# A ring of six pairs of weight units in place of seven, with the order of the units computed anew

## The diff under test

The constant `PAIRS` goes from 7 to 6.

```diff
-PAIRS = 7
+PAIRS = 6
 WOVEN = 3
 LAG, TILES = 3, 5
```

## The program it belongs to

```python
h = rms_norm(x, pre_norm_w)
z = h @ w_in                       # 2048 x 17488, all float32
o_ret = retention(rq, rk * HD ** -0.5, rv)            # 8 heads of 128
o_dsa = dsa_attention(aq, ak, av, iq, ik, iw, top_k)  # 8 heads, 128 keys chosen per query
y_mem = silu(mg) * memory_cross_attention(mq, mem, mem_norm_w, w_mem_kv)  # 4 heads of 256
merged = (sigmoid(g_ret) * (y_ret @ w_up_ret) + sigmoid(g_dsa) * (y_dsa @ w_up_dsa)
          + sigmoid(g_mem) * (y_mem @ w_up_mem))
out = x + rms_norm(merged @ w_o, post_norm_w)
```

## Baseline

| | before |
|---|---|
| time, median of 3 runs (lowest, highest) | 646.63 us (646.45, 646.91) |
| the profiled execution, its own time | 646.72 us |
| span of its slowest core (core 6) | 644.9 us |
| spans of all cores | 641.5 to 644.9 us |
| TensorE busy, matmuls (share of the span) | 587.5 us (91%) |
| VectorE, ScalarE, GpSimd busy | 163.9, 162.2, 23.6 us |
| moved by DMA | 210.12 MB, mean 326 GB/s |

### Its profile

The page is one execution under the profiler, slowest core; times in us unless marked ns, Lnnn a source line. Parts: engine busy times, 40 slices in busy tenths (PEclk is TensorE's granted clock), DMA queues, the critical chain, the costliest instruction groups (busy, mean ns, idle before and its releaser), DMA issues.

```text
span 644.9 us, 9884 instructions; the slowest of 8 cores (641.5 to 644.9 us)
## 1 busy us (share of the span) xinstructions
PE 587.5 (91%) x4112; PEld 349.6 (54%) x4112; DVE 163.9 (25%) x329; ACT 162.2 (25%) x377; POOL 23.6 (4%) x31
## 2 busy tenths in 40 slices
PE   4678999999999999999999999999998999966684
PEld 2125677676766756545666576666665567411121
DVE  2030331322221237311782330001232510211002
ACT  1101454333442422222111311113444222000010
POOL 1000300000000000000000000000000000000000
PEclk9979999999999999999999999999999999999988
DMA  8999999999999999999999999999999999999992
GB/s 242 331 338 330 333 335 338 324 333 335 341 325 334 335 329 331 333 333 338 333 333 336 328 333 339 327 338 337 333 337 340 327 341 333 333 338 338 338 338 88
DMA packets 29565, 210.12 MB, mean 326 GB/s; under 512 B 3409, under 2 KB 3537, under 8 KB 4305
## 3 DMA queue, kind: packets, MB, share of 16 engines
q1 hardware_dynamic: 29522, 209.50, 97.0%
HBM read 208.96 MB, written 0.52 MB: 325 GB/s over the span
## 4 chain that ended last, share of the span: by engine, by line
PE 66%; DMA 26%; DVE 4%; SPq 1%; ACT 1%; issue 1%; DVEq 0%; ACTq 0%
PE ps L992 26%; DMA raw<-stream 22%; PE ps L1149 7%; PE ps L1012 5%; PE ps L1128 4%; DMA ik_raw<-ikw 4%; PE ps L1074 3%; PE ps L1129 3%; PE ps L1130 3%; PE ps L1075 2%; PE ps L1076 2%; PE ps L1026 2%; PE ps L1040 1%; PE ps L1080 1%; PE ps L1123 1%; PE ps L1070 1%
## 5 line engine op out<-in xcount | busy, mean ns | idle before, releaser
L992 PE MATMUL ps<-raw,own 128*64 128x512 f32 x832 | 202.0, 613 | 10.1 <-DMA raw<-stream 10.1
L992 PEld LDWEIGHTS ps<-raw,own 128*64 128x64 f32 x832 | 54.0, 139 | 97.2 <-issue 76.8
L848 ACT ACTIVATE ut<-ps,nw 128x512 f32<-128x512 f32 (+1 forms) x48 | 29.5, 615 | 141.0 <-PE ps L1123 115.7
L1440 DVE SCALAR_TENSOR_TENSOR tr<-ps,nw,tr 128x384 fp32r<-128x384 f32 (+1 forms) x48 | 27.5, 573 | 139.9 <-ACT tr L831 139.8
L1012 PEld LDWEIGHTS ps<-raw,q 128*64 128x64 f32 x768 | 43.2, 137 | 23.2 <-issue 22.4
L1012 PE MATMUL ps<-raw,q 128*64 128x128 f32 x768 | 51.3, 275 | 2.5 <-DVE tr L1440 1.4
L1149 PE MATMUL ps<-raw,ut 128*64 128x128 f32 x768 | 52.3, 279 | 0.0
L815 ACT ACTIVATE kz<-ps 128x512 f32<-128x512 f32 (+1 forms) x48 | 25.3, 527 | 106.3 <-PE ps L1012 106.2
L1128 PE MATMUL ps<-pt_hi,xh 128*128 128x512 f32 (+1 forms) x128 | 46.2, 361 | 0.7 <-DVE mark L1534 0.7
L992 PE MATMUL ps<-raw,m_own 128*64 128x512 f32 x128 | 33.8, 661 | 12.2 <-DMA raw<-stream 12.0
L1149 PEld LDWEIGHTS ps<-raw,ut 128*64 128x64 f32 x768 | 41.1, 137 | 6.3 <-issue 0.6
(11 more groups left out here) (201 smaller groups left out, 623.4 us busy)
## 6 DMA issues: line engine op xcount, KB each, us to landing
raw<-stream SPq DMA_DIRECT2D x197, 1024.0 KB, 15.4
raw<-stream SPq DMA_DIRECT2D x2, 512.0 KB, 16.8
ik_raw<-ikw SPq DMA_DIRECT2D x1, 640.0 KB, 25.1
x_again<-own_rows SPq DMA_DIRECT2D x1, 512.0 KB, 3.3
out<-o_rows SPq DMA_DIRECT2D x2, 256.0 KB, 2.2
cst<-consts SPq DMA_DIRECT2D x1, 130.0 KB, 4.6
nw<-norms SPq DMA_DIRECT2D x1, 20.0 KB, 3.3
post_row<-post_w SPq DMA_DIRECT2D x1, 8.0 KB
```

What stands on the lines that cost most here:

```text
L848: nc.scalar.activation(dst, src, ACT.Copy, scale=nw[:, col:col + 1]).then_inc(u_ready, 1)
L992: ins = mm(ps[T * par:T * par + T, GROUP_BANKS[p], :], rows[:, k, :], w[:, GC * par:GC * par + GC], start=k == 0, stop=k == units_of(name) ...
L1440: V.scalar_tensor_tensor(out=lo, in0=ps[:, keys_bank(n), 0 if m == M else P:columns(m)], scalar=nw[:, col:col + 1], in1=hi.bitcast(F32), o ...
```

## On the chip

New time over old: 1.0058, so slower.

| | before | after |
|---|---|---|
| time, median (lowest, highest), 4 runs each | 646.77 us (646.45, 647.19) | 650.39 us (649.76, 651.53) |
| ratio to before, 95% interval | | 1.0058 (1.004 to 1.0075) |
| the profiled execution, its own time | 646.72 us | 650.79 us |
| spans of the cores | 641.5 to 644.9 us | 644.1 to 649.0 us |
| TensorE busy | 587.5 us | 583.9 us |

The change costs 3.6 us. In some executions of any kernel here the cores of one die or of both show a lower granted clock and take some per cent longer; the ratios leave those executions out. The page after has these lines for those of the earlier trace rows: the queue of fetches, and the fetches of weights with the median time from issue to landing.

A forecast was written before the change was run, and what follows sets the result against it. The weight stream was taken to bound the kernel: 627 us for 209.5 MB, first fetch at 2 us, some 11 us of work after the last landing. The change summed to 0, giving 646.9 us, between 645.7 and 650.5.

The forecast's parts named there:

- The stream bounds the kernel, and its bytes don't change: Whole span: the weight stream, queue busy for 97.0%, moves 209.50 MB; 209.5 MB cost 627 us, and the change removes none.
- Each fetch is issued one pair later at the same order: Issues into the ring: a slot must be free one earlier, so each fetch is issued about 3.14 us later.
- What is queued at the tightest point: In 130:250 us: least landing time 9.2 us, 2.9 pairs, becomes 6.1 us, 1.9 pairs; the queue doesn't run dry.
- The cost of a fetch beside its bytes: Each fetch in the stream: a pair was priced by its bytes alone, 1.049 MB / 334 GB/s = 3.14 us.
- Landings stay where they were: Whole stream: with two pairs still queued at the worst point, landings don't move; sum 0, perhaps some tenths of a microsecond.
- Slots of kept pairs as the way to a slower kernel: Slower case, chance 0.28: late-freed kept slots drain the queue by half a microsecond or so at eight to ten places, 651 us.
- The new order of the units costs nothing: TensorE: projection units woven in sooner, same number of products; idle time at the end stays behind the stream, no cost.

## Afterwards

### Why the prediction was wrong

The forecast was no difference, 646.9 us between 645.7 and 650.5. The measured 650.39 us is inside that range, at its upper edge, but the kernel became slower by 0.58% (0.4 to 0.75%), clear of the noise, which had been given 0.28.

- **The stream bounds the kernel, and its bytes don't change: right.** 209.50 MB before and after, and the queue busy for 97.0% of both spans.
- **Each fetch is issued one pair later at the same order: right.** The issue that waits for the same kept pair of x came at 94.8 us before and at 94.6 us after, and it carried the pair that stands one earlier in the stream.
- **What is queued at the tightest point: the step that failed.** The prediction took 130 to 250 us for the tightest stretch, divided the least time from issue to landing there, 9.2 us, by 3.14 us per pair, called that 2.9 queued pairs, 1.9 after the change, and took a queue that isn't empty for enough. Three things were wrong in it. The 9.2 us hold the fetch itself: 6.3 us of stream, two pairs, were ahead of it, so that one pair less leaves about one. The tightest place after the change was another: behind the gap of 9.5 us in the issues at 95 us, where 4.5 to 8.0 us were ahead before, by core, and 2.8 to 5.1 us after. And a queue that isn't empty is not enough: in all traces a fetch with 3.5 us or more ahead landed 3.1 us after the one before it, and one with 2 to 3 us ahead 4.3 us after it. On the slowest core after the change 2.8 us were ahead; the fetch needed 7.6 us and landed 4.8 us after the one before, 1.7 us more than its bytes take. In 130 to 250 us the least and the median time to landing came to 7.5 and 12.8 us, not to the 6.1 and 10.7 us of the estimate.
- **The cost of a fetch beside its bytes: put at nothing.** In a ring of five pairs, at the order of the kernel before, the like fetch found the queue empty on three cores and took 5.4 to 7.7 us from issue to landing, while 3.14 us is its share of a full stream. The Trainium skill, page "DMA: Bandwidth & Descriptors", section "Anatomy of one DMA — SWDGE (gpsimd) path", has a fixed cost of about 2.0 us in each DMA, mostly the receipt of the last byte, beside bytes over 436 GB/s. That is for DMAs issued by GpSimd; worked out for a pair it gives 4.4 us as an estimate. The traces here, with fetches issued by SyncE while seven other cores stream, agree that there is a cost beside the bytes, but their times are longer, and the measured ones are used above.
- **"Landings stay where they were": wrong in consequence.** After the gap of 9.5 us in the issues the rate was 299, 264, 295 and 322 GB/s in four windows of 4 us, 1.9 us of stream lost on the slowest core, by (35 + 70 + 39 + 12) x 4 / 334. The step was about 1.6 us in the median core, and the whole stream was 4.6 us late by its end.
- **Slots of kept pairs as the way to a slower kernel: the mechanism was named as the rival and was at work, mis-sized in number.** It was priced at half a microsecond or so at eight to ten places, 651 us. It was two large places, 1.6 us at 95 us and 2.4 us from 436 to 489 us, and a slow loss of 1.4 us between 108 and 248 us, which is not shown to come from the kept pairs. That eight to ten small losses and these few larger ones come to nearly the same time, 651 and 650.39 us, is luck.
- **The new order of the units costs nothing: right in a ring of seven, not tested in a ring of six.** With seven pairs and the order for six the kernel took 1.0002 of the time before (0.998 to 1.0023).

The main cause of the outcome is the shorter ring. With it alone, at the order of the kernel before, the time rose by 0.30% (0.09 to 0.52%) of the 0.58%, and in the window of 96 to 128 us the stream ran at 305 GB/s, against 329 GB/s with seven pairs and the new order on the same chip. The intervals are too wide to say whether the rest is noise or the order and the short ring together. Twelve times in a run a pair of x or mem holds its slot until TensorE has turned it; SyncE issues in the order of the ring, so for up to 10 us nothing is issued, whatever is free behind it. On the slowest core of each, seven pairs held 7.5 us of stream at that moment and six held 2.8 us, and the queue runs short. With those slots freed early, at six pairs (the tokens turned from their rounded copy, without the low part), both large dips vanished (from 304 to 340 GB/s at 96 to 128 us, from 303 to 336 GB/s at 432 to 464 us) and the kernel took 643.31 us where the changed one took 645.2 us and the one before about 641.5. The other half remained. In that run the stream, now ahead, had to wait at 233 us for a slot that TensorE, busy for 14.8 of the 16 us, frees no sooner (290 GB/s at 224 to 240 us, against 320 in the changed kernel), so six pairs allow no longer lead there; whether that accounts for the half is not shown.

### What to carry to other kernels

To judge whether a ring can be shortened, look at the fetches behind its long gaps between two issues, and take the landing of the fetch before minus the issue of this one: that, and not the time from issue to landing, is the work queued ahead, and the median tells nothing of it. Take off what the shorter ring takes away, and see that enough is left; here, with 1 MB fetches, 3.5 us was enough and 2.8 us was not. A ring that is served in order is as deep as its slowest slot lets it be: slots held for long, here by pairs that are kept until they are turned, deserve to be freed early or to lie outside the ring. Adding a wait to a saturated engine to free a slot can cost more than the slot is worth: the kernel in which TensorE waited 10.6 us for GpSimd took 655.56 us, against 651.92 us with six pairs and the slots held, though in the order for seven.

### What was not expected of the hardware

The share of busy DMA engines stayed at 0.98 while the rate fell to 264 GB/s on one core (100 to 104 us); on another it fell to 0.85 with 207 GB/s (core 1, 96 to 100 us). So a stream that runs short is to be looked for in GB/s over windows of some microseconds, and not in the share. The low rate lasted for some 15 us after a gap in the issues that left the queue nearly empty, although four fetches were issued within 3 us at its end; why the packets stay slow for so long no run here shows. And on the chip whose cores 4 to 7 were granted 0.97 to 0.98 of the clock, the kernel with seven pairs and the order for six dipped at 224 to 240 us as well as at 450 us: to 285 to 315 GB/s on these four cores, where the others, at 0.98 to 0.99, had 315 to 333. That the lower clock of TensorE is the reason, which then frees slots later, was not tested, and this kernel ran on no other chip.
